# Differential attention in the order of own-row work: attention weights times rows of x, then the value weights; rows of x and mem turned on TensorE; another order of the blocks

## The chip, the cores and the metric

One Trainium2 chip, all 8 NeuronCores, one launch of one program without exchange between the cores. The metric is the device time of the slowest core in microseconds (us). Each core computes 32 of the 256 output rows and streams all the weights it needs from HBM for itself.

## The reference, cut to what matters

```python
hn = rmsnorm(x, norm_mix_g);  z = hn @ w_in            # 256 x 2048 times 2048 x 5120
u, v = gelu(z[:, :1024]), gelu(z[:, 1024:2048])        # gating part, 8 heads
q, k = rmsnorm(z[:, 2048:3072]), rmsnorm(z[:, 3072:4096])
vd = z[:, 4096:]                                        # values of 8 heads of 128
a  = softmax(q0 k0^T + bias) - lam * softmax(q1 k1^T + bias)    # per head, causal
out_diff = rmsnorm(a @ vd) * 0.8                        # a: 8 x 256 x 256
h = x + concat(gate(u, v), out_diff) @ w_out
h = h + cross_attention(rmsnorm(h), rmsnorm(mem), w_cq, w_ckv, w_co)    # 4 heads of 512, 256 rows of mem
h = h + peer(rmsnorm(h), peer_wq, keys, U, V)           # 8 heads, top 16 of 128 x 128 experts, rows of U and V gathered
```

For a head, `a @ vd = a @ (hn @ Wd) = (a @ hn) @ Wd`. The kernel before computes it in the first way, with `vd` for all 256 rows; the kernel after in the second, for 32 rows.

## The kernel before

**Blocks, units, tiles.** Every projection is cut in blocks of 512 output columns, named by a letter and a number: k, q, v, d, u from `w_in` (two each: keys, queries, gating v, values of the attention, gating u), o0 to o3 from `w_out`, c0 to c3 (keys of mem) and y0 to y3 (values of mem) from `w_ckv`, x0 to x3 from `w_cq`, w0 to w3 from `w_co`, p0 to p3 from `peer_wq`. A block has 8 units (`UNITS`), each two chunks of 128 of the 2048 contraction rows. Two units make one DMA of 1 MB, called a tile here.

**Two kinds of work.** k, v, d and c need all rows (v one half of them) and go as split work (`SPLIT`): ScalarE rounds a unit's weights into `w_hi` (L444), VectorE takes the rest `w_lo` (L612), and TensorE makes for each chunk and each half of the rows three matmuls of 128x512 (L941 to L943): 12 in a unit, 6 for v. Their stationary operands are `hn_hi` and `hn_lo`, made by L453 and L617 from transposed x (for k, v, d), later from transposed mem (for c). The other blocks are own-row work: 32 rows, L951, one fp32 matmul of 128x512 a chunk into the column group `k % 4`, four column groups in turn. The result of an own-row block is copied to `y` and turned (L971).

**Order.** `SEGMENTS` is the order of tiles, written by hand; both the DMA stream of SyncE and the walk of all engines follow it:

```python
SEGMENTS = ("k0 q0 " * 4, "k1 q1 v0 " * 4, "d0 v1 u0 " * 4, "d1 d1 u1 d1 u1 d1 u1 u1", "c0 c0 o0 o1 c0 o0 o1 c0 o0 o1 o0 o1",
            "c1 o2 o3 " * 4, "c2 x0 x0 c2 x0 x0 c2 x1 x1 c2 x1 x1", "c3 x2 x2 c3 x2 x2 c3 x3 x3 c3 x3 x3",
```

then y0 to y3, w0 to w3, p0, p1, a pause of four steps of two, p2, p3. Small work is hung on these steps: `side(name, r)` runs on each engine r + 1 units after the last unit of the block `name`. So the scores of the attention stand at q1 + 14 (L1016), its softmax at 15 to 19, the turned weights `aT` at 22 and 23 (L1023), and the product of `aT` and `vd` at d1 + 1 (L1030). Each x block has such a chain: turn at 2, mean at 5 (L1063), scores at 7 (L1073), softmax at 8, turn at 10 (L1078), and for x1 and x3 the products with the rows of mem at 12 and 14 (L1090).

**The ring.** `raw` holds 20 units, 10 tiles. SyncE issues a tile (L338) when the one ten places before it has been used (L328). In the ring stand also four parts of transposed x (`x_parts`, 512 KB each) beside k0, and four of transposed mem (`mem_parts`) beside c0; `mem` by rows comes with d0 into `memr`.

**The end.** After p1 the chosen experts' rows are fetched by GpSimd, 64 gathers of 1 MB in 9 places (L427), multiplied with x on VectorE (L730) and summed on TensorE (L1123).

## Time and profile before

| | |
|---|---|
| time, median of 3 runs | 681.31 us (679.57 to 718.53) |
| profiled execution | 679.98 us; span 678.1 us on core 7, the spans of the cores 669.8 to 678.1 |
| TensorE busy | 483.4 us (71%), 2512 matmul records |
| VectorE, ScalarE, GpSimd busy | 281.3, 178.8, 123.2 us |
| DMA | 219.04 MB, mean 323 GB/s; 150.93 MB on SyncE's queue, 67.69 on GpSimd's |
| chain that ended last | DMA 45%, TensorE 40%, VectorE 6%, ScalarE 3% |

Time is in us from the span's start. TensorE's busy time is an interval from the start to the modelled end of each matmul, and these overlap: a split matmul has a record of about 0.4 us, but one starts every 0.23. An fp32 matmul of 32 or 128 columns of weights has two records. So costs are read from starts, not from busy time.

### The profile page before, as it was taken

To read this page: it belongs to the slowest core of one execution; us is meant where nothing else is said; L and a number is where in the kernel's file an instruction comes from. 1 tells how busy PE (TensorE), PEld (TensorE's weight loads), DVE (VectorE), ACT (ScalarE), POOL (GpSimd) and SP (SyncE) were. 2 spreads that over 40 slices of the span, in tenths; PEclk is the share of its full clock that TensorE was granted. 3 is DMA by queue.
4 is the path that set the end of the run, shared out by engine and by line. 5 is a ranking of instruction groups with operands and counts; after the bars stand their busy time and mean duration, and the time that the engine had idled before them with its cause. 6 is when DMAs were issued, how large, how long until landed. Compare 5 with 4: busy or idle time off the path is not lost.

```text
span 678.1 us, 6540 instructions; the slowest of 8 cores (669.8 to 678.1 us)
## 1 busy us (share of the span) xinstructions
PE 483.4 (71%) x2512; PEld 274.0 (40%) x2512; DVE 281.3 (41%) x440; ACT 178.8 (26%) x283; POOL 123.2 (18%) x134
## 2 busy tenths in 40 slices
PE   1899997999997999999999777674253333333333
PEld 1557765776664757657746221131140000000000
DVE  2784567544553334353131000015658434343333
ACT  3445455582643233254040100112011000000000
POOL 4562020010000101000000001003634523532310
PEclk9899998999898899999999855777566555555555
DMA  7999999998779999999889999999999999999996
GB/s 243 336 337 318 326 339 345 338 339 285 218 237 321 338 347 336 340 334 325 319 258 344 346 348 340 327 340 339 345 344 340 328 335 337 338 345 335 326 338 249
DMA packets 31199, 219.04 MB, mean 323 GB/s; under 512 B 3757, under 2 KB 3765, under 8 KB 5312
## 3 DMA queue, kind: packets, MB, share of 16 engines
q1 hardware_dynamic: 21600, 150.93, 66.4%
q0 software_dynamic: 9568, 67.69, 29.3%
q8 instruction: 20, 0.33, 0.2%
q14 instruction: 11, 0.09, 0.0%
HBM read 218.34 MB, written 0.27 MB: 322 GB/s over the span
## 4 chain that ended last, share of the span: by engine, by line
DMA 45%; PE 40%; DVE 6%; ACT 3%; issue 3%; POOL 1%; SPq 1%; POOLq 0%; ACTq 0%; DVEq 0%
DMA place<-in_peer_v,index 18%; DMA raw<-in_peer_wq 9%; PE ps L951 8%; PE ps L941 7%; PE ps L942 7%; PE ps L943 7%; DMA raw<-in_w_in 4%; DMA raw<-in_w_co 4%; DMA third<-in_peer_u,index 3%; DMA raw<-in_x_parts 3%; PE ps L971 2%; DMA third<-in_peer_v,index 2%; PE ps L1090 2%; PE ps L1123 2%; DMA raw<-in_w_ckv 2%
## 5 line engine op out<-in xcount | busy, mean ns | idle before, releaser
L612 DVE TENSOR_TENSOR w_lo<-raw,w_hi 128x1024 fp32r<-128x1024 f32 x80 | 100.0, 1262 | 105.5 <-ACT w_hi L444 105.2
L941 PE MATMUL ps<-w_hi,hn_hi 128*128 128x512 f32 x288 | 119.9, 416 | 20.0 <-DVE w_lo L612 19.9
L942 PE MATMUL ps<-w_lo,hn_hi 128*128 128x512 f32 x288 | 115.5, 401 | 0.0
L943 PE MATMUL ps<-w_hi,hn_lo 128*128 128x512 f32 x288 | 115.1, 400 | 0.0
L444 ACT ACTIVATE w_hi<-raw 128x1024 fp32r<-128x1024 f32 x80 | 83.5, 1056 | 114.1 <-PE ps L943 61.5
L951 PE MATMUL ps<-raw,hg 128*32 128x512 f32 x384 | 68.8, 677 | 14.0 <-DMA raw<-in_peer_wq 10.9
L941 PEld LDWEIGHTS ps<-w_hi,hn_hi 128*128 128x128 f32 x288 | 56.1, 195 | 52.3 <-DVE w_lo L612 24.4
L1123 PE MATMUL ps<-place,picked 128*32 128x512 f32 x120 | 28.4, 1027 | 49.4 <-DMA place<-in_peer_v,index 45.1
L943 PEld LDWEIGHTS ps<-w_hi,hn_lo 128*128 128x128 f32 x288 | 55.9, 194 | 12.6
L942 PEld LDWEIGHTS ps<-w_lo,hn_hi 128*128 128x128 f32 x288 | 56.0, 194 | 10.7
L590 ACT ACTIVATE act_u<-act_u 128x1 f32<-128x1 f32 x32 | 6.5, 203 | 184.8 <-DVE act_u L730 184.8
L951 PE MATMUL ps<-raw,stat 128*32 128x512 f32 x256 | 44.3, 795 | 14.1 <-DMA raw<-in_w_co 13.4
L410 POOL TENSOR_TENSOR sqo<-h 128x128 f32<-128x128 f32 x8 | 3.6, 455 | 277.1 <-DVE h L676 277.1
L971 PE MATMUL ps<-four,y 128*128 128x32 f32 x192 | 31.0, 311 | 27.9 <-ACT y L468 27.9
L971 PEld LDWEIGHTS ps<-four,y 128*128 128x128 f32 x192 | 29.4, 232 | 48.5 <-issue 48.1
L730 DVE CUSTOM_DVE_ANT_0 place<-place,memr 128x2048 f32<-128x2048 f32 x14 | 32.2, 2300 | 36.2 <-DMA place<-in_peer_u,index 36.2
L730 DVE CUSTOM_DVE_ANT_0 second<-second,memr 128x2048 f32<-128x2048 f32 x12 | 27.5, 2291 | 29.3 <-DMA second<-in_peer_u,index 29.3
L1123 PE MATMUL ps<-second,picked 128*32 128x512 f32 x72 | 16.9, 1007 | 31.9 <-DMA second<-in_peer_v,index 28.3
L468 ACT ACTIVATE y<-ps 128x512 f32<-128x512 f32 x24 | 14.1, 593 | 83.4 <-PE ps L951 83.4
L1123 PEld LDWEIGHTS ps<-place,picked 128*32 128x32 f32 x120 | 3.7, 138 | 72.8 <-DVE picked L900 45.2
L617 DVE SCALAR_TENSOR_TENSOR hn_lo<-raw,smalls,hn_hi 128x256 fp32r<-128x256 f32 x32 | 21.5, 731 | 24.8 <-ACT hn_hi L453 24.8
L951 PEld LDWEIGHTS ps<-raw,hg 128*32 128x32 f32 x384 | 12.2, 115 | 37.6 <-issue 23.7
(210 smaller groups left out, 474.5 us busy)
## 6 DMA issues: line engine op xcount, KB each, us to landing
raw<-in_w_in SPq DMA_DIRECT2D x40, 1024.0 KB, 23.4
raw<-in_w_ckv SPq DMA_DIRECT2D x32, 1024.0 KB, 13.0
raw<-in_w_out SPq DMA_DIRECT2D x16, 1024.0 KB, 10.4
raw<-in_w_cq SPq DMA_DIRECT2D x16, 1024.0 KB, 16.0
raw<-in_w_co SPq DMA_DIRECT2D x16, 1024.0 KB, 23.7
raw<-in_peer_wq SPq DMA_DIRECT2D x16, 1024.0 KB, 29.1
raw<-in_x_parts SPq DMA_DIRECT2D x4, 512.0 KB, 16.6
memr<-in_mem SPq DMA_DIRECT2D x1, 2048.0 KB, 28.9
```

The costliest lines, as they stand in the source:

```text
L444: act.activation(w_hi[:, n % NH], raw[:, i % RAW], ACT.Copy).then_inc(hi_done, 1)
L468: act.activation(y[:, TURN[name] % 2], ps[bank][:], ACT.Copy).then_inc(evac, 1)
L612: TT(w_lo[:, i % RAW], raw[:, i % RAW], w_hi[:, NTH_UNIT[b, r] % NH].bitcast(F32), ALU.subtract).then_inc(lo_done, 1)
L617: ins = STT(hn_lo[:, k], raw[:, i % RAW, c * TOK:(c + 1) * TOK], smalls[:, gain + k:gain + k + 1], hn_hi[:, k].bitcast(F32), ALU.mult, ALU ...
L730: dve.tensor_tensor_reduce(row, row, x4, 1.0, 0.0, ALU.mult, ALU.add, act_u[:, n:n + 1]).then_inc(dotted, 1)
L941: pe.matmul(o, sh, wh, start=(k == 0), stop=False)
L942: pe.matmul(o, sh, wl, start=False, stop=False)
L943: ins = pe.matmul(o, sl, wh, start=False, stop=(k == KC - 1))
L951: ins = pe.matmul(ps[bank][q], s, raw[:, i % RAW, kk * NB:(kk + 1) * NB], start=(k < 4), stop=(k >= KC - 4))
L971: ins = pe.matmul(ps[4][:, c * OWN:(c + 1) * OWN], y[:, a % 2, c * P:(c + 1) * P], four[:], start=True, stop=True)
L1090: ins = pe.matmul(ps[5][:, at:at + 2 * OWN], memr[:, m, k * P:(k + 1) * P], pT[:, m], start=(m == 0), stop=(m == 1))
L1123: ins = pe.matmul(ps[0][OWN * s:OWN * (s + 1)], picked[:, n % 4], slots[i % SLOTS][:, s * NB:(s + 1) * NB], start=False, stop=(n == PICKS ...
```

## The change

The attention's output is made as (weights x rows of x) x value weights. After `aT`, 32 matmuls (q1 + 24 to 31) multiply the untransposed rows of x, kept in `natural`, by `aT` for all 8 heads at once; ScalarE and VectorE write the result, scaled, to `seen`. Blocks d0 and d1 are own-row work then: for each chunk four matmuls, one a head, with 128 columns each, into four column groups. Their result is turned and normed as before. `w_hi`, `w_lo` and `vd` for d go.

x comes by rows, 4 x 512 KB (`x_rows`, outside of the ring), and mem by rows, 2 x 1 MB, into the same `natural`, issued by GpSimd once the 32 matmuls are done. Both are transposed on TensorE into PSUM (`turn_rows`, 32 transposes each), from where L453's and L617's successors read them. `x_parts` and `mem_parts` go, and with them the mixed ring. The sum of squares of mem moves from v1 + 1 to 5 to c0's own steps. The order of blocks is another. Waits and side steps are moved to fit.

```diff
-AFTER = 24
+AFTER = 34
...
-SEGMENTS = ("k0 q0 " * 4, "k1 q1 v0 " * 4, "d0 v1 u0 " * 4, "d1 d1 u1 d1 u1 d1 u1 u1", "c0 c0 o0 o1 c0 o0 o1 c0 o0 o1 o0 o1",
-            "c1 o2 o3 " * 4, "c2 x0 x0 c2 x0 x0 c2 x1 x1 c2 x1 x1", "c3 x2 x2 c3 x2 x2 c3 x3 x3 c3 x3 x3",
-            *(f"{b} " * 4 for b in ("y0", "y1", "y2", "y3", "w0", "w1", "w2", "w3", "p0", "p1", "pause", "p2", "p3")))
+SEGMENTS = ("k0 " * 4, "k1 q0 q1 " * 4, "v0 v1 " * 4, "u0 u1 " * 4, "d0 d1 d0 d1 c0 d0 c0 d1 c0 d0 c0 d1",
+            "o0 o1 c1 " * 4, "o2 c2 o3 " * 4, "c3 x0 x0 c3 x0 x0 c3 x1 x1 c3 x1 x1",
+            *(f"{b} " * 4 for b in ("x2", "x3", "y0", "y1", "y2", "y3", "w0", "w1", "w2", "w3", "p0", "p1", "pause", "p2", "p3")))
...
-OWN_BLOCKS = [b for b in ORDER if b[0] in "quoxywp"]
+OWN_BLOCKS = [b for b in ORDER if b[0] in "qudoxywp"]
...
-    BANK[_b] = 5 if _b == "k0" else 0 if _b[0] in "kdc" else 2 + sum(o[0] not in "kdc" for o in BANK) % 2
+    BANK[_b] = 5 if _b == "k0" else 0 if _b[0] in "kc" else 2 + sum(o[0] not in "kc" for o in BANK) % 2
...
-PART = {"x": 4, "m": 4}
 WIDE = 2
+STREAM = [(b, r) for b, r in SCHEDULE if r % WIDE == 0]
+PLACE = {(b, r + j): WIDE * i + j for i, (b, r) in enumerate(STREAM) for j in range(WIDE)}
...
+SPLIT = "kcv"
+SPLITS = []
 for _b, _r in SCHEDULE:
-    if _r % WIDE == 0:
...
+        mem_squares = second[:, 0:2048].rearrange("p (k c) -> p k c", c=P)
...
+        seen = second[:, 2048:6144].rearrange("p (k n) -> p k n", n=DIFF_H * OWN)
...
+        natural = sb("natural", [P, 2 * D])
+        rows_of = natural[:].rearrange("p (k m c) -> p k m c", m=2, c=P)
+        x4 = natural[:, 0:D]
+        keysT = natural[:, D:2 * D].rearrange("p (a k) -> p a k", k=NK)
...
-        LAST_HN = max(AT[b, UNITS - 1] for b in ORDER if b[0] in "kdv")
+        LAST_HN = max(AT[b, UNITS - 1] for b in ORDER if b[0] in "kv")
+
+        MEM_FROM = AT["d1", 3]
...
+            return ps[r % 4 if kind == "x" else 5 + r % 2]
...
+            for i, (b, r) in enumerate(STREAM):
+                if i >= RAW // WIDE:
+                    b0, r0 = STREAM[i - RAW // WIDE]
+                    sp.wait_ge(used, AT[b0, r0 + WIDE - 1] + 1)
+                if b == "k0":
+                    j = r // WIDE
+                    sp.dma_start(natural[:, 1024 * j:1024 * (j + 1)], x_rows[j]).then_inc(x_in[j], 16)
+                name, first = SOURCE[b[0]]
+                at = PLACE[b, r] % RAW
...
+            for j in range(4):
+                part = slice(1024 * min(j, 1), 1024 * min(j, 1) + 1024)
+                x_ = natural[:, 1024 * j:1024 * (j + 1)]
+                pool.wait_ge(x_in[j], 16)
+                g.run(pool.tensor_tensor(squares[:, part], x_, x_, ALU.mult))
                 if j:
-                    pool.wait_ge(x_squared, j + 1)
-                    g.run(pool.tensor_tensor(squares[:, 0:part], squares[:, 0:part], squares[:, at:at + part], ALU.add))
...
+            pool.wait_ge(seen_ps, 8)
+            for j in range(2):
+                pool.dma_start(natural[:, D * j:D * (j + 1)], mem[j]).then_inc(mem_in[j], 16)
...
+                        act.wait_ge(x_turned if kind == "x" else mem_turned, r + 1)
...
+                if name == "c0" and r in (2, 3):
+                    m = r - 2
+                    if m == 0:
+                        act.wait_ge(v_sum, 1)
+                        act.wait_ge(k_turned, 4)
+                        act.wait_ge(mem_in[0], 16)
+                        act.wait_ge(mem_in[1], 16)
+                    st.run(act.activation(mem_squares, rows_of[:, :, m], ACT.Square, accum_out=mss[:, m:m + 1]))
+                if name == "c0" and r == 4:
+                    root(rsm[:], mss, 1.0 / D).then_inc(mem_root, 1)
...
+                    for kt in range(2):
+                        ins = act.activation(aT[:, kt].rearrange("p h t -> p (h t)"), ps[5][:, kt * TOK:(kt + 1) * TOK], ACT.Copy, scale=rsx[:, kt:kt + 1])
+                    ins.then_inc(aT_out, 1)
+                if name == "q1" and r in (24, 26, 28, 30):
+                    act.wait_ge(seen_ps, r - 24 + 1)
+                    for c in range(PAIR):
+                        k = PAIR * (r - 24) + c
+                        ins = act.activation(seen[:, k], ps[5][:, c * TOK:(c + 1) * TOK], ACT.Copy, scale=smalls[:, G_MIX + k:G_MIX + k + 1])
+                    ins.then_inc(seen_out_a, 1)
...
+                if name == "q1" and r in (25, 27, 29, 31):
+                    dve.wait_ge(seen_ps, r - 24 + 1)
+                    for c in range(PAIR):
+                        k = PAIR * (r - 24) + c
+                        ins = TS(seen[:, k], ps[6][:, c * TOK:(c + 1) * TOK], smalls[:, G_MIX + k:G_MIX + k + 1], None, ALU.mult)
+                    ins.then_inc(seen_out_d, 1)
+                if kind == "d" and r == 2:
+                    dve.tensor_copy(qT[:, 4 * b:4 * b + 4], turned_in(name)).then_inc(d_turned, 1)
...
+            def turn_rows(kind, r):
+
+                for c in range(PAIR):
+                    k = PAIR * r + c
+                    if kind == "x":
+                        pe.wait_ge(x_in[k // 4], 16)
+                    else:
+                        pe.wait_ge(mem_in[k // 8], 16)
+                    for m in range(2):
+                        at = c * TOK + m * P
+                        ins = pe.transpose(turned_bank(kind, r)[:, at:at + P], rows_of[:, k, m], ident[:])
+                ins.then_inc(x_turned if kind == "x" else mem_turned, 1)
...
+                if kind == "d":
+                    pe.wait_ge(seen_out_d if r % 2 else seen_out_a, r // 2 + 1)
...
+                    elif kind == "d":
+
+                        for n in range(4):
+                            head = 4 * b + n
+                            ins = pe.matmul(ps[bank][OWN * n:OWN * (n + 1), 0:P], seen[:, k, head * OWN:(head + 1) * OWN],
+                                            raw[:, i % RAW, kk * NB + n * P:kk * NB + (n + 1) * P], start=(k == 0), stop=(k == KC - 1))
...
+                if name in ("k0", "c0") and r + 2 < UNITS:
+                    turn_rows("x" if kind == "k" else "m", r + 2)
+                if u == MEM_FROM:
+                    for n in range(2):
+                        turn_rows("m", n)
...
-                    for h in range(DIFF_H):
-                        for kt in range(2):
-                            ins = pe.matmul(ps[6][:, h * OWN:(h + 1) * OWN], vd[:, kt, h * P:(h + 1) * P], aT[:, kt, h],
-                                            start=(kt == 0), stop=(kt == 1))
-                    ins.then_inc(o_ps, 1)
...
+                if name == "q1" and r in range(24, 32):
+                    n = r - 24
                     pe.wait_ge(aT_out, 1)
-                    pe.wait_ge(evac, NUM["d1"] + 1)
-                    for h in range(DIFF_H):
-                        for kt in range(2):
-                            ins = pe.matmul(ps[6][:, h * OWN:(h + 1) * OWN], vd[:, kt, h * P:(h + 1) * P], aT[:, kt, h],
-                                            start=(kt == 0), stop=(kt == 1))
-                    ins.then_inc(o_ps, 1)
-                if name == "d1" and r == 2:
+                    if n >= 2:
...
+                if name == "d1" and r == 3:
...
-                    if b == 0:
-                        pe.wait_ge(o_ready, 1)
-                    else:
+                    if b:
                         pe.wait_ge(c_out_a, b)
                         pe.wait_ge(c_out_d, b)
-                    if b >= 2:
-                        pe.wait_ge(x_exp, 2 * b - 3)
...
+            pe.wait_ge(ident_in, 1)
+            for n in range(2):
+                turn_rows("x", n)
...
```

## Rows read from the trace of the kernel before

**Rows 1.** The page: span, and GB/s in 40 slices of 16.95 us.

```profile
span 678.1 us, 6540 instructions; the slowest of 8 cores (669.8 to 678.1 us)
GB/s 243 336 337 318 326 339 345 338 339 285 218 237 321 338 347 336 340 334 325 319 258 344 346 348 340 327 340 339 345 344 340 328 335 337 338 345 335 326 338 249
```

**Rows 2.** Timeline of SyncE: start, length, count of DMAs issued.

```profile
365.22 7.95 SPq L338 DMA_DIRECT2D raw<-in_w_co  x4
```

**Rows 3.** Timeline of TensorE: its start, k0's end, y0's start, y2's start.

```profile
13.83 0.80 PE L941 MATMUL ps<-w_hi,hn_hi 128*128 128x512 f32 x1 [13.83 <-DVE w_lo L612]
...
48.05 1.05 PE L951 MATMUL ps<-raw,hg 128*32 128x512 f32 x4
...
344.67 0.62 PE L951 MATMUL ps<-raw,vd 128*32 128x512 f32 x2
...
369.26 1.44 PE L951 MATMUL ps<-raw,second 128*32 128x512 f32 x6
```

**Rows 4.** DMA issues: engine, count, KB each, median us to landing.

```profile
memr<-in_mem SPq DMA_DIRECT2D x1, 2048.0 KB, 28.9
...
bias<-toep_rows POOLq DMA_DIRECT2D x8, 64.0 KB, 8.8
...
place<-in_peer_u,index POOLq DMA_INDIRECT x14, 24.2
```

**Rows 5.** Stretches: length, PE, PEld, DVE, ACT, POOL busy, PEclk, DMA, GB/s.

```profile
140.00:160.00 20.00, 20.00 (x102) 14.93 (x102) 10.66 (x12) 15.86 (x24) 1.90 (x1) 1.00 0.90 309
...
180.00:200.00 20.00, 19.27 (x95) 14.00 (x92) 14.06 (x23) 13.19 (x22) 0.00 (x0) 0.99 0.71 231
...
240.00:260.00 20.00, 18.25 (x100) 12.43 (x99) 7.81 (x14) 7.25 (x10) 0.90 (x2) 1.00 0.99 339
```

**Rows 6.** Timeline of TensorE: one round of c1, o2, o3.

```profile
229.23 1.92 PE L951 MATMUL ps<-raw,stat 128*32 128x512 f32 x16
231.08 0.50 PE L941 MATMUL ps<-w_hi,hn_hi 128*128 128x512 f32 x1
...
236.76 1.92 PE L951 MATMUL ps<-raw,stat 128*32 128x512 f32 x16
```

**Rows 7.** Timeline of TensorE: transposes, scores, aT, attention's output, h into PSUM.

```profile
108.62 1.03 PE L999 MATMUL ps<-ident,second 128*128 128x128 f32 x8
...
121.69 3.61 PE L1016 MATMUL ps<-second 128*128 128x256 f32 x16
...
138.98 1.89 PE L1023 MATMUL ps<-sel,logit 128*128 128x64 f32 x16
...
173.04 3.73 PE L1030 MATMUL ps<-aT,vd 128*128 128x32 f32 x32 [0.45 <-ACT vd L480]
...
505.62 2.90 PE L1117 MATMUL ps<-ident,h 128*32 128x128 f32 x26
```

**Rows 8.** Groups by form: busy us, mean ns, idle before them.

```profile
L612 DVE TENSOR_TENSOR w_lo<-raw,w_hi 128x1024 fp32r<-128x1024 f32 x80 | 100.0, 1262 | 105.5 <-ACT w_hi L444 105.2
...
L617 DVE SCALAR_TENSOR_TENSOR hn_lo<-raw,smalls,hn_hi 128x256 fp32r<-128x256 f32 x32 | 21.5, 731 | 24.8 <-ACT hn_hi L453 24.8
...
L453 ACT ACTIVATE hn_hi<-raw,smalls 128x256 fp32r<-128x256 f32 x32 | 13.6, 497 | 11.6 <-DMA raw<-in_x_parts 11.6
...
L951 PEld LDWEIGHTS ps<-raw,hg 128*32 128x32 f32 x384 | 12.2, 115 | 37.6 <-issue 23.7 <-DMA raw<-in_peer_wq 5.5 <-DVE hg L668 3.4
```

**Rows 9.** Timeline of TensorE: u0's first and second tile.

```profile
100.43 1.06 PE L951 MATMUL ps<-raw,hg 128*32 128x512 f32 x8
...
117.80 1.07 PE L951 MATMUL ps<-raw,hg 128*32 128x512 f32 x8
```

**Rows 10.** Timeline of TensorE: after o1's end, first c2 matmul, first c3 matmul.

```profile
219.31 1.92 PE L971 MATMUL ps<-four,y 128*128 128x32 f32 x8
...
256.45 0.48 PE L941 MATMUL ps<-w_hi,hn_hi 128*128 128x512 f32 x1
...
294.92 0.50 PE L941 MATMUL ps<-w_hi,hn_hi 128*128 128x512 f32 x1
```

More of the change, by code:

```diff
@@ L150, in run, with hybrid_layer @@
         self.settle()
-def hybrid_layer(nc, x_parts, mem_parts, x_own, mem, small, onehot, rel_bias, w_in, w_ckv, w_out, w_cq, w_co, peer_wq,
+def hybrid_layer(nc, x_rows, x_own, mem, small, onehot, rel_bias, w_in, w_ckv, w_out, w_cq, w_co, peer_wq,
                  keys, peer_u, peer_v, out):
@@ L239, in hybrid_layer @@
         ps = [ctx.enter_context(nc.psum_tensor(f"ps{i}", [P, NB], F32)) for i in range(8)]
[L242 removed]
+        raw_in = [sem(f"raw_in{s}") for s in range(RAW // WIDE)]
         hi_done, lo_done, used, evac = sem("hi_done"), sem("lo_done"), sem("used"), sem("evac")
@@ L969, in turn @@
                 pe.wait_ge(evac, NUM[name] + 1)
-                for c in range(4):
+                if kind == "d":
+                    ins = pe.transpose(ps[4][:, 0:P], y[:, a % 2, 0:P], ident[:])
+                for c in range(0 if kind == "d" else 4):
                     ins = pe.matmul(ps[4][:, c * OWN:(c + 1) * OWN], y[:, a % 2, c * P:(c + 1) * P], four[:], start=True, stop=True)
@@ L978, in side @@
                 if name == "k0":
-                    if r == 0:
-                        pe.wait_ge(consts, 1)
-                        pe.wait_ge(x_sums, 1)
-                        for m in range(2):
-                            ins = pe.matmul(ps[7][:, m:m + 1], squares[:, m * P:(m + 1) * P], ones_d[:, 0:1], start=True, stop=True)
-                        ins.then_inc(x_mean, 1)
                     if r == 1:
@@ L989, in side @@
                         pe.wait_ge(own_sums, 1)
-                        pe.wait_ge(x_norm, 1)
-                        pe.matmul(ps[7][:, 32:32 + OWN], ones_d[:], sqo[:, 0], start=True, stop=True).then_inc(x_mean, 1)
+                        pe.matmul(ps[7][:, 32:32 + OWN], ones_d[:], sqo[:, 0], start=True, stop=True).then_inc(own_mean, 1)
                 if name == "k1" and r in (11, 13):
@@ L1089, in side @@
                             for m in range(2):
-                                ins = pe.matmul(ps[5][:, at:at + 2 * OWN], memr[:, m, k * P:(k + 1) * P], pT[:, m], start=(m == 0), stop=(m == 1))
+                                ins = pe.matmul(ps[5][:, at:at + 2 * OWN], rows_of[:, k, m], pT[:, m], start=(m == 0), stop=(m == 1))
                         ins.then_inc(x_ctx, 1)
@@ L1143, in transposed, with by_chunk, pieces @@
         return x.T.reshape(KC, P, -1).transpose(1, 0, 2)
-    def parts(x, kind):
-        return np.ascontiguousarray(transposed(x).reshape(P, -1, 1, PART[kind] * TOK).transpose(1, 0, 2, 3))
+    def by_chunk(x):
+        return x.reshape(2, P, KC, P).transpose(1, 2, 0, 3).reshape(P, -1)
+    def pieces(x, many):
+        return np.ascontiguousarray(by_chunk(x).reshape(P, many, -1).transpose(1, 0, 2))
     x, mem = a["x"][0], a["mem"][0]
     shared = {
-        "mem_parts": parts(mem, "m"), "mem": np.ascontiguousarray(mem.reshape(2, P, D).transpose(1, 0, 2)),
+        "mem": pieces(mem, 2),
         "w_in": projection(a["w_in"][0]), "w_ckv": projection(a["w_ckv"][0]), "w_out": projection(a["w_out"][0]),
@@ L1177 @@
         assert small.shape[1] == SMALL
-        maps.append({**shared, "x_parts": parts(x[np.concatenate(chunks)], "x"), "x_own": np.ascontiguousarray(transposed(x[P * chunk + own])),
+        maps.append({**shared, "x_rows": pieces(x[np.concatenate(chunks)], 4), "x_own": np.ascontiguousarray(transposed(x[P * chunk + own])),
                      "small": np.ascontiguousarray(small), "onehot": (np.arange(BUCKETS + 1)[:, None] == bucket[None, :]).astype(np.float32)})
```

197 lines of the change are left out of this document (78 added, 119 removed).

## The prediction

> **What bounds the kernel now.** I read the slices of the page first. The transfers move some 338 GB/s in the full slices and fall short in four places: the first slice, slices 10 to 12 (285, 218, 237 GB/s), slice 20 (258) and the last [rows 1]. Against 340 GB/s the slices from 1 to 21 lack 573 GB/s-slices, and 573 / 340 x 16.95 us = 28.6 us; without the 4.8 us of the start that is 24 us in which the transfer engines had nothing to do. From slice 22 to 39 none is under 326. So the kernel is two kernels. Up to about 369 us a transfer may only start when TensorE has freed its place in the ring, ten tiles (1 MB each) ahead; afterwards the transfers run without a break to the end. A change can win only by bringing forward the last moment at which the ring waits for TensorE, or by moving fewer bytes if nothing waits any more.
>
> That moment is read from the issues of SyncE: the four w0 tiles of peer work are issued from 365.22 to 373 us, paced by the y0 and y1 tiles ten places ahead [rows 2]. On TensorE the last y1 tile ends and y2 begins at 369.3 us [rows 3]. I call a tile's number in the stream j, so y1's last is 96. Unhindered, tile j would start at about 13 + 3.1 (j - 1) us (1.049 MB / 338 GB/s = 3.1 us; 2.8 MB of x and small inputs first), plus 12.4 us for mem and mem_parts, 2.1 MB each [rows 4]. For tile 106 that is 351 us, against the 369 at which its place came free: 18 us of lag, the larger part of the 24. From 220 to 380 us TensorE is hardly idle (18.3 of 20 us in its worst stretch), and in 140 to 200 us, where DMA is down to 231 to 309 GB/s, it is busy 19.3 to 20 of 20 us [rows 5]. The path is TensorE's, from 13.83 us, its first matmul [rows 3], to 369.3 us.
>
> **The rates of that path.** A round of the c1 block (one split tile and two own-row tiles) takes 236.76 - 229.23 = 7.53 us; the two own-row tiles take 1.85 of it (the split tile's first matmul comes that much behind), so a split tile costs 5.7 us, an own-row tile 0.93, a v tile (half the matmuls) 2.85 [rows 6].
>
> **What goes.** d0 and d1 as split work: 8 tiles x 5.7 = 45.5 us, and the 32 small matmuls of L1030, 3.7 us [rows 7]. With them go 16 units of w_hi on ScalarE and of w_lo on VectorE, 1.26 us each [rows 8]. That was under TensorE's 2.85 us per unit, so this counts nothing in the sum. mem_parts, 2.1 MB or 6.2 us of DMA, goes too: it is worth nothing while TensorE is late, and 6.2 us only if TensorE is no longer late.
>
> **What comes.** (a) The 32 products of attention weights and rows of x, 128x256: the 8 score matmuls of the same shape take 3.6 us [rows 7], so 0.45 each and 14.4 in all. (b) 64 transposes of 128x128 on TensorE: 8 take 1.03 us [rows 7], so 8.2 us. Half of them lie in k0, where TensorE waits for VectorE anyway; I count the 4.1 of mem, up to 8.2 at most, none at least. (c) d as own-row work: per tile 16 matmuls with 128 moving columns instead of 4 with 512. Never seen here. From below it costs an own-row tile, 0.93 us; from above one record after the other as in L1117 (26 records of 128 columns in 2.90 us, the last one's own 0.4 included, so 0.1 us each [rows 7]), 32 records, 3.2 us. I take 2.0, nearer to the lower row because that one has the four column groups in turn as d will: 16 us, from 7.5 to 26.
>
> On the column groups the rows show 8 records of 512 columns in 0.93 us [rows 6], where the first two alone already last 0.62 from start to end [rows 3], so four run together. The Trainium skill (TensorEngine Tiling (Array Packing), Key Properties) says that tiles operate independently and load weights and multiply in parallel; by it d would sit at the lower end and the path be 8 us shorter. It enters as part of the second rival.
>
> **The walk through the new order**, as times at which TensorE is through with a block. k0: it took 34.2 us from 13.83 to 48.05 with three q0 tiles in between [rows 3]; without these 31, and it starts 1 us later for the first transposes: 46. k1 q0 q1, 12 tiles: 4 x 7.53, and 2 for turns and means: 78. v0 v1: 8 x 2.85 = 22.8, 7 for the k transposes, means and scores, and 7 of stalls, since the same side chain on VectorE and ScalarE cost 7 in the round 100.43 to 117.80, which should have taken 10.5 [rows 9]: 115. Then the wait that matters: the u tiles (7.4 us) can't cover the chain scores, softmax, weights, aT, and now the 32 products stand behind it. From the scores' start to aT's was 17.3 us before (121.69 to 138.98) [rows 7], paced partly by the steps between; I take 13, then 2 for aT, 1 for its copy, 2 for the gating waiting for v, and 8 steps of 0.45 x 4 + 0.49: 148. Next d and c0: mem is issued only now, by GpSimd, because it overwrites the rows of x. Four d tiles (8 us) cover its first half, if that lands in about 8 us; then transpose, ScalarE 1, VectorE 1.5 + 1.3 [rows 8], 4 us of idle TensorE with some of the next tile at the lower clock: the first c0 tile ends at 148 + 20. The other three with their transposes and four d tiles: 3 x 5.45 + 3 + 8, rounded 27: 195 (tile 44). Before, TensorE had done k, q, v, d, u, c0, o0 and o1 by 219.3 [rows 10]; after it does so by about 205, 14 less.
>
> From there the work is the same, in another order. o0 o1 c1: 33.5; o2 c2 o3: 36.7, as from 219.3 to 256.0 (c2 begins at 256.45 after its wait); c3 x0 x1: 38.9, as from there to 294.9 [rows 10]. Then x2, x3, y0 and y1 without a c block among them: before, the chain of x3 beside y0 and y1 took 24.4 us (344.9 to 369.3 [rows 3]); twice such a stretch, with x2's small parts and 4 us of naked waits for the softmax: 52.7. Sum 161.8, and tile 96 is done at 356.8 (195 + 161.8) instead of 369.3: 12.5 us earlier. The new unhindered start of tile 106 is 345 us, so the ring is still late and the whole 12.5 counts. Span 678.1 - 12.5 = 665.6, and with the 1.9 us around it (679.98 - 678.1) 667.5; the profiled run lies 1.3 under the median of 681.31. A measurement of this kernel tells 2% from no change; 2% below the median is 667.7. My number lies on that edge.
>
> **Rivals.**
> First, the transfers are the end of it: TensorE gains 18 us or more up to tile 96, so that only the bytes count. Span 678.1 - 18 - 6.2 = 654, time 656. For it: d at 0.93 a tile (8.6 less), fewer stalls in v; against it: x1 to x3 exposed.
>
> Second, the mem transfer is late. mem before took 28.9 us for 2 MB on SyncE's queue, a gather on GpSimd's queue 24.2 us for 1 MB in a full queue, and 64 KB still 8.8 [rows 4]. If the first half takes 24 instead of 8 while TensorE has 8 us of d, c0 starts up to 16 later: tile 96 at 370 to 373, time 681 to 685, no change. Against it: at 148 the ring is nearly drained, because TensorE is late. The Trainium skill (DMA: Bandwidth & Descriptors, Queues, rings and completion order) has each DMA engine take turns between the queues; by it mem gets at least half the rate beside SyncE's tiles, 6.2 us for its first MB, and this rival falls.
>
> Third, slower: the column groups of d don't overlap and each record also shows its weight load. The load is 0.11 us (L951 [rows 8]), the record 0.1: 32 x 0.21 = 6.8 us a tile, 54 instead of 16, more than the 45.5 that split work cost. Tile 96 at 395, time 705. It decides from 2.0 + 12.5 / 8 = 3.6 us a tile on; beyond 5.3 it is slower by over 2%. For it only that no row has this form; against it that L951's loads of the same width hide today.
>
> That the change doesn't do what it says is out: the bytes and the matmul counts will show.
>
> **How the numbers follow.** The forecast, between 660 and 675, has 0.52; the first rival (654 to 660) 0.22; the second (675 to 685) 0.18; the third (over 690) 0.08. The forecast's own bounds: d 7.5 to 26 us around 16 gives -8.5 to +10. Range 654 to 681: it leaves out the third rival and about half of the second. Faster by over 2% (under 667.7): the first rival and half of the forecast, 0.48; slower by over 2% (over 695): 0.07; the rest 0.45.
>
> **What would show it.** DMA bytes 216.9 MB. L1030's successor matmuls 32 at 0.45 us; d tiles about 2 us each. TensorE idle just before the first c0 matmul, released by hn_lo. w_co's first issues at about 353 us instead of 365, and no DMA gap after. The gap of slices 10 to 12 smaller and later, another between c3 and y2. Wrong if TensorE stalls in v or u by over 10 us more than counted, if PE's clock is down to 0.5 for long in the u blocks, or if mem lands over 15 us after its issue.

## The result, and the profile after

The changed kernel takes 673.69 us (median of 4 runs, 672.04 to 673.99) against 681.99 for the kernel before (median of 4, 679.57 to 718.53, in the same session): ratio 0.9883, 95% interval 0.9854 to 0.9912. That is 8.3 us or 1.2% less: inside the range of 654 to 681, in the forecast's own case (660 to 675), 6.2 us above its number. It is short of the 2% from which the prediction would have called the kernel faster. The profiled execution took 672.04 us, with a span of 670.2 on core 2. Where the cores of one launch are granted different clocks below, times are compared between cores of like clock.

The page of the kernel after: span, granted clock and GB/s in 40 slices of 16.76 us, and the bytes.

```profile
span 670.2 us, 6699 instructions; the slowest of 8 cores (661.1 to 670.2 us)
...
PEclk9999989698999999999999557566556555555555
...
GB/s 239 337 341 318 330 330 340 342 191 253 317 280 318 342 341 337 341 330 337 348 342 340 334 339 340 345 343 334 330 342 338 344 344 323 339 347 338 342 329 201
DMA packets 30767, 216.95 MB, mean 324 GB/s; under 512 B 3709, under 2 KB 3717, under 8 KB 4752
```

The gap of 258 GB/s at 340 us [rows 1] has gone. The gap near the start of the attention has stayed; it now fills five slices from 134 to 218 us (191, 253, 317, 280, 318). Counted as time that the transfers fall short of 340 GB/s, all slices but the first and the last lack 24.4 us before and 20.4 after, the last 4.5 before and 6.8 after. With 2.09 MB fewer at 340 GB/s, 6.1 us, the balance is -6.1 - 4.0 + 2.3 = -7.8 us, and the span shrank by 7.9. By this account most of the gain goes with the bytes of `mem_parts`, which the prediction held to be worth nothing while TensorE is late (late: behind the moment at which an unhindered transfer could start). The account says where the time is, not what each edit alone would give.

TensorE's path was shortened all the same. Timeline of SyncE (start, length, count), core 2 of the kernel after, the answer to [rows 2]:

```profile
350.37 7.95 SPq L330 DMA_DIRECT2D raw<-in_w_co  x4
```

Timeline of TensorE, same core, the answers to [rows 3], then to [rows 7 and 9] for the stretch from scores to d:

```profile
12.87 0.79 PE L965 MATMUL ps<-w_hi,hn_hi 128*128 128x512 f32 x1 [4.49 <-DVE w_lo L609]
...
50.44 1.06 PE L981 MATMUL ps<-raw,hg 128*32 128x512 f32 x8
...
83.49 1.92 PE L1007 MATMUL ps<-four,y 128*128 128x32 f32 x8 [4.03 <-DVE eights L757]
...
109.51 3.61 PE L1045 MATMUL ps<-second 128*128 128x256 f32 x16
...
114.43 3.63 PE L981 MATMUL ps<-raw,hg 128*32 128x512 f32 x28
120.56 2.00 PE L1052 MATMUL ps<-sel,logit 128*128 128x64 f32 x16 [2.51 <-DVE logit L813]
...
124.16 3.62 PE L1037 MATMUL ps<-smalls,second 128*128 128x32 f32 x16
...
129.56 3.65 PE L1062 MATMUL ps<-aT,natural 128*128 128x256 f32 x8
133.15 1.05 PE L981 MATMUL ps<-raw,hg 128*32 128x512 f32 x4
134.13 1.99 PE L1062 MATMUL ps<-aT,natural 128*128 128x256 f32 x8
...
154.31 1.08 PE L972 MATMUL ps<-raw,second 128*32 128x128 f32 x32
...
163.19 1.55 PE L933 MATMUL ps<-ident,natural 128*128 128x128 f32 x8 [4.04 <-DMA natural<-in_mem]
167.17 0.77 PE L965 MATMUL ps<-w_hi,hn_hi 128*128 128x512 f32 x1 [2.43 <-DVE w_lo L609]
...
197.28 1.08 PE L972 MATMUL ps<-raw,second 128*32 128x128 f32 x32
...
354.45 1.44 PE L981 MATMUL ps<-raw,second 128*32 128x512 f32 x6
```

The y2 block is reached at 354.45 instead of 369.26, 14.8 us earlier, and the span gained 7.9. The difference was given back before it could count. Stretches of core 2 after (length, busy PE, PEld, DVE, ACT, POOL, PEclk, DMA share, GB/s):

```profile
120.00:140.00 20.00, 19.44 (x77) 11.57 (x77) 4.79 (x8) 2.82 (x8) 0.00 (x0) 0.74 0.85 300
140.00:160.00 20.00, 19.15 (x202) 13.10 (x200) 3.57 (x9) 4.57 (x8) 1.16 (x2) 1.00 0.61 203
160.00:180.00 20.00, 14.38 (x90) 11.58 (x91) 8.22 (x12) 7.24 (x13) 0.00 (x0) 0.83 0.98 317
180.00:200.00 20.00, 19.22 (x176) 14.73 (x175) 12.44 (x20) 15.71 (x24) 0.00 (x0) 1.00 0.89 276
...
340.00:360.00 20.00, 20.00 (x162) 12.22 (x160) 2.87 (x7) 2.79 (x7) 0.00 (x0) 1.00 1.00 340
```

From 340 to 360 us the transfers run at 340 GB/s while TensorE works without a pause. In the kernel before the same stretch had the DMA at a share of 0.88:

```profile
340.00:360.00 20.00, 19.15 (x126) 8.57 (x124) 6.58 (x20) 9.32 (x18) 0.00 (x0) 1.00 0.88 270
```

So the moment at which the ring last starves has moved from y0, y1 to the c0 block. What the new chain of waits shows there, core 2 after (start, length, what):

```profile
151.64 1.94 PE ps L1062 x8
153.58 0.29 issue
153.87 9.28 DMA natural<-in_mem
163.15 0.04 issue
163.19 0.71 PE ps L933 x4
```

The chain reads: all 32 products, then the first MB of mem, then the transposes, then `hn_lo` and `w_lo`, then c0: a serial chain of 13.3 us from 153.9 to 167.2, of which four d tiles cover some 5.

### The profile page after: what moved, and what is told of

Same layout as the page of the kernel before. It is cut to its first block, busy times and chain, and to the rows that moved or that the text cites. A ratio compares the mean times of both kernels' runs of the same rounds, so it can differ in the third digit from the quotient of the medians.

```text
span 670.2 us, 6699 instructions; the slowest of 8 cores (661.1 to 670.2 us)
## 1 busy us (share of the span) xinstructions
PE 471.8 (70%) x2670; PEld 263.2 (39%) x2670; DVE 259.5 (39%) x435; ACT 160.1 (24%) x266; POOL 119.9 (18%) x127
## 2 busy tenths in 40 slices
DMA packets 30767, 216.95 MB, mean 324 GB/s; under 512 B 3709, under 2 KB 3717, under 8 KB 4752
## 4 chain that ended last, share of the span: by engine, by line
PE 45%; DMA 40%; DVE 6%; issue 4%; ACT 3%; POOL 2%; SPq 0%; POOLq 0%; DVEq 0%; ACTq 0%
DMA vd<-in_peer_u,index 14%; PE ps L981 10%; DMA raw<-in_peer_wq 8%; PE ps L965 8%; PE ps L967 7%; PE ps L966 7%; DMA raw<-in_w_co 5%; DMA place<-in_peer_v,index 4%; DMA third<-in_peer_u,index 3%; DVE w_lo L609 3%; PE ps L1062 3%; PE ps L1118 2%; DMA third<-in_peer_v,index 2%; PE ps L1007 2%; DMA natural<-in_mem 1%
## 5 line engine op out<-in xcount | busy, mean ns | idle before, releaser
L609 DVE TENSOR_TENSOR w_lo<-raw,w_hi 128x1024 fp32r<-128x1024 f32 x64 | 81.4, 1282 | 65.5 <-ACT w_hi L434 64.4
L965 PE MATMUL ps<-w_hi,hn_hi 128*128 128x512 f32 x224 | 94.8, 423 | 10.4 <-DVE w_lo L609 10.3
L966 PE MATMUL ps<-w_lo,hn_hi 128*128 128x512 f32 x224 | 90.1, 402 | 0.0
L967 PE MATMUL ps<-w_hi,hn_lo 128*128 128x512 f32 x224 | 89.9, 401 | 0.0
L434 ACT ACTIVATE w_hi<-raw 128x1024 fp32r<-128x1024 f32 x64 | 67.5, 1058 | 60.6 <-PE ps L967 50.1
L965 PEld LDWEIGHTS ps<-w_hi,hn_hi 128*128 128x128 f32 x224 | 43.8, 196 | 32.7 <-DVE w_lo L609 11.5
L967 PEld LDWEIGHTS ps<-w_hi,hn_lo 128*128 128x128 f32 x224 | 43.6, 194 | 10.1
L730 DVE CUSTOM_DVE_ANT_0 place<-place,natural 128x2048 f32<-128x2048 f32 x14 | 32.1, 2292 | 35.0 <-DMA place<-in_peer_u,index 35.0
L730 DVE CUSTOM_DVE_ANT_0 second<-second,natural 128x2048 f32<-128x2048 f32 x12 | 27.5, 2291 | 30.4 <-DMA second<-in_peer_u,index 30.4
L470 ACT ACTIVATE y<-ps 128x512 f32<-128x512 f32 (+1 forms) x26 | 14.8, 570 | 99.6 <-PE ps L981 99.6
L614 DVE SCALAR_TENSOR_TENSOR hn_lo<-ps,smalls,hn_hi 128x256 fp32r<-128x256 f32 x32 | 14.0, 479 | 37.8 <-ACT hn_hi L444 37.8
L418 POOL DMA_INDIRECT place<-in_peer_u,index x14 | 17.4, 1246 | 56.7 <-PE ps L981 33.2
## 6 DMA issues: line engine op xcount, KB each, us to landing
raw<-in_w_in SPq DMA_DIRECT2D x40, 1024.0 KB, 17.3
```

What stands on the lines that cost most here:

```text
L418: pool.indirect_dma_start(out=slots[i % SLOTS], out_offset=None, in_=peer_u if kind == "u" else peer_v, in_offset=bass.IndirectOffsetOnAxi ...
L434: act.activation(w_hi[:, n % NH], raw[:, PLACE[b, r] % RAW], ACT.Copy).then_inc(hi_done, 1)
L470: act.activation(y[:, TURN[name] % 2, 0:cols], ps[bank][:, 0:cols], ACT.Copy).then_inc(evac, 1)
L609: TT(w_lo[:, at], raw[:, at], w_hi[:, NTH_UNIT[b, r] % NH].bitcast(F32), ALU.subtract).then_inc(lo_done, 1)
L730: dve.tensor_tensor_reduce(row, row, x4, 1.0, 0.0, ALU.mult, ALU.add, act_u[:, n:n + 1]).then_inc(dotted, 1)
L965: pe.matmul(o, sh, wh, start=(k == 0), stop=False)
```

## The experiments

**How they are compared.** In these sessions some cores of most launches had a mean granted clock of 0.74 to 0.76 (a record of the products takes 437 ns there instead of 379), and they set the median times. So beside the medians I compare the cores whose mean clock in the profiled run is 0.77 or more, called full-clock cores, by two intervals: span less the start of the first product (P), and span less the start of the last one (Q). Q leaves out what the products cost; both leave out everything before. For the kernel after Q is 515.3 us in the first session (8 cores, 513.2 to 517.0) and 514.4 in c1 (4 cores), so differences under about 1.5 us are noise, and single cores of this one kernel lie between 512.8 and 517.0. Q is not quite free of what happened before it: four of these 12 cores lost clock ahead of the products (see e10) and have a mean Q of 516.5, the other eight 514.2. Where that bears on a reading, cores are compared with their like. e8, e9, e10 and c2 ran on another chip than the other experiments, where the kernel after was not run unchanged; e10, which leaves the path alone where the clock stays up, has a Q of 514.0 and a P of 535.9 there, near c1's.

| run | median us (runs) | cores | mean span | P | Q |
|---|---|---|---|---|---|
| after, first session | 673.69 (4) | 8 | 665.7 | 537.9 | 515.3 |
| c1, the kernel after again | 684.22 (4) | 4 | 663.8 | 536.6 | 514.4 |
| e1, first half of mem earlier | 685.08 (4) | 2 | 665.2 | 534.5 | 511.1 |
| e2, and its transposes earlier | 680.31 (6) | 2 | 658.0 | 529.0 | 506.4 |
| e5, and products in pairs | 674.44 (4) | 2 | 655.0 | 527.8 | - |
| e9, e5 with the old order of c | 684.85 (6) | 6 | 659.2 | 531.7 | - |
| e4, 8.2 us more TensorE at c0 | 691.83 (4) | 6 | 674.8 | 545.4 | 522.5 |
| e3, 8.2 us more TensorE at y0 | 703.87 (4) | 4 | 666.2 | 538.7 | 516.0 |
| e7, 2.1 MB copied before c0 | 683.39 (5) | 4 | 670.0 | 540.2 | 517.4 |
| e8, 2.1 MB copied at w0 | 695.47 (5) | 7 | 678.5 | 548.9 | 525.9 |
| e10, wait before aT filled | 679.99 (5) | 6 | 662.6 | 535.9 | 514.0 |
| e6, kernel before, 8.2 us more at y0 | 718.65 (5) | | | | |
| c2, kernel before again | 703.38 (6) | 6 | 672.4 | | |

(e5 and e9 regroup the products, so Q doesn't compare there. The eighth core of e8, at 0.763, is left out of its row; its Q is 529.9.) The kernel before, run beside them, had medians of 712.56 (e1 to e4), 712.57 (c1, e5 to e7) and 713.68 us (c2, e8 to e10), with some cores at a mean clock of 0.70 to 0.73, where none of c1's was; the fastest of these took 694.34, 694.79 and 695.54. The theory is that after the change the transfers last starve, that is wait for a place in the ring, at c0 (A in the expectations); the main rival is the prediction's own step, that TensorE is still late at y0 and y1.

**e3 and e4: the same TensorE work at two places.** 36 matmuls of the split form that nobody reads, at y0's or at c0's first tiles.

```diff
+                if (name, r) == ("y0", 0):          # e3;  e4: ("c0", 4), bank 7, other moving operand
+                    for _ in range(36):
+                        pe.matmul(ps[1][:], hn_hi[:, 0, 0:P], w_hi[:, 0, 0:NB], start=True, stop=True)
```

> 36 more matmuls of 128x512 on TensorE ahead of y0's first, at 0.227 us each 8.2 us, their result unused. Theory A: TensorE is about 6 us ahead of the point where tile 106 could start (354 us against 345 plus the 15 lost at c0), so 0 to 2 us longer, 673.7 to 676. Theory B: the full 8 us, 682. Theory C: 0.

> The same 36 matmuls (8.2 us at the full clock) inside c0, ahead of its unit 4. Theory A: the full 8 us, 682, and the transfers' gap between 134 and 218 us longer by as much. Theory B: also 8 us, since the path of TensorE runs through both places. Theory C: 0. Together with the run before, A is 0 to 2 there and 8 here, B 8 and 8, C 0 and 0.

Measured: at c0 Q rose by 8.1 us against c1; at y0 by 1.6 against c1 and 0.7 against the first session, about nothing. Five of e4's six cores had lost clock ahead of the products, and against such cores the rise is 6.3 us, 6.5 on the sixth: most of the 8.2, not surely all. For e3 the same comparison gives 0.1 and 1.1. The runs of e3 scatter from 686.8 to 723.5; the two nearest to c1's 682.8 to 684.9 took 686.8 and 689.2, some 4 us more, and there cores of lower clock end last. Stretches of e3, core 6 (span 659.4, with the 8.2 us in it):

```profile
320.00:340.00 20.00, 19.58 (x115) 12.07 (x118) 3.12 (x9) 6.35 (x10) 0.00 (x0) 1.00 0.92 307
340.00:360.00 20.00, 20.00 (x163) 12.22 (x155) 2.88 (x7) 2.22 (x6) 0.00 (x0) 1.00 0.96 330
```

and the stretch of e4, core 6, that holds the added work:

```profile
180.00:200.00 20.00, 20.00 (x124) 16.32 (x122) 6.20 (x9) 10.27 (x14) 0.00 (x0) 1.00 0.50 184
```

Eight us more of TensorE at c0 halve the transfers there; at y0 they leave 307 and 330 GB/s. TensorE had about 7 us in hand at y0 on the cores with full clock. On the cores of lower clock the contrast is weaker: Q rose by 3.1 us at y0 (520.5 to 523.6, four cores) and by 5.5 at c0 (526.0, two cores). The first session, in which the prediction was measured, had only full-clock cores in its profiled run.

**e6 and c2: the kernel before.** e6 is e3's edit in the kernel before, at y0's third tile; c2 is that kernel unchanged.

> The kernel before with 36 more matmuls of 128x512 (8.2 us) on TensorE ahead of y0's fifth unit, result unused. If in the kernel before the ring's last late moment is at x3, y0 and y1, as the prediction read it, the full 8 us on top of the kernel before, a ratio of 1.012. If that moment is c0's in this kernel as well, 0.

> The kernel before, unchanged, with a profile on this chip. On the chip of the first two sets the kernel before took 712.6 us and the changed one 684.2, 4.0% less, against 1.2% less on the chip of the prediction. If that is TensorE's granted clock (mean 0.745 to 0.75 on most cores there, 0.77 to 0.79 on the first chip), the kernel before loses more to it because more of its path is TensorE's: its span should grow over 678 us by about the seconds that split matmuls lose at the lower clock, and its transfers should show gaps at c3 to y1 as well as before c0. If the chip is one with the full clock, 680 us.

Measured: 718.65 us against 712.57, 6.1 of the 8.2 us come through. Sorted by the mean clock of the core, over all runs of that session: two cores at 0.79 and 0.80 had 679.1 us against 674.0 for four of the kernel before, and those between 0.71 and 0.735 had 715.1 (22 cores) against 708.0 (32). So in the kernel before y0 did lie on the path, as the prediction read it; the change itself took it off. c2's profiled run, 695.03 us, is near its fastest. Its six cores of full clock had a mean span of 672.4, against 663.8 for c1's four: 8.6 us, the same gain as in the first session. The two other cores had 691.8 and 693.2. On core 0 the transfers fall short from 300 to 360 us, most in the middle of it:

```profile
320.00:340.00 20.00, 20.00 (x101) 13.28 (x99) 4.04 (x6) 4.91 (x8) 0.00 (x0) 0.81 0.56 172
```

c1's four cores of that kind had a mean of 679.4, so by these the gain is 13 us. The fastest executions of the second session give 11 to 12 us (694.79 against 682.78 and 683.75, 1.7%). Its medians differ by 28 us (712.57 to 684.22), but they compare cores of the kernel before at 0.70 to 0.73 with cores at 0.745 to 0.76, and that difference of clock is not shown to be an effect of the change. So the change gained 8 to 9 us on full-clock cores and more on cores of lower clock. That the kernel before loses more to a lower clock because more of its path lies on TensorE rests on e6 and on this row; it was not varied by itself.

**e1, e2 and e5: shorten the chain before c0.** e1 lets GpSimd issue the first MB of mem after four of the eight product steps, since these have read its place; e2 also hangs the first transposes of mem two units earlier; e5 also makes the products in four steps of two instead of eight.

```diff
-            pool.wait_ge(seen_ps, 8)
             for j in range(2):
+                pool.wait_ge(seen_ps, 4 * (j + 1))      # e1
...
-        MEM_FROM = AT["d1", 3]
+        MEM_FROM = AT["d1", 1]                          # e2
...
-                if name == "q1" and r in range(24, 32):
-                    n = r - 24
+                for n in (r - 25, r - 24) if name == "q1" and r in (25, 27, 29, 31) else ():   # e5
```

> The first half of mem is issued after 4 of the 8 steps of products instead of after all 8. Theory A (the ring's last late moment lies at c0, tiles 37 to 54; after 218 us TensorE has some 7 us in hand): TensorE's 4.0 us of idle before the transposes of mem goes and the first c0 matmul comes about 4 us earlier, so the time falls by about 4 us against the changed kernel's 673.7, to 669.5. Theory B (as the prediction had it: the last late moment is at y0 and y1): also 4 us less. Theory C (the transfers lose time elsewhere, at the tail or in their rate): no change, 673.7.

> As the run before, and the first transposes of mem stand after two d tiles instead of four, so that the work of ScalarE and VectorE on the first hn and w units lies beside two d tiles. Theory A: another 2 us, 667.5, since 2.4 us of idle between transposes and first c0 matmul are then covered by 2 us of d. Theory B: the same. Theory C: no change.

> The changed kernel once more, as the measure for the other runs on this chip. Cores at a mean granted clock above 0.775: span less the time of the first product matmul 538 us, as in its first profile (535.1 to 540.6 on eight cores).

> As e2 (first half of mem early, transposes after two d tiles), and the 8 steps of products stand two by two between two u units each, not one by one. A u unit between two steps takes 0.98 us, two together as a tile 0.98 as well, so 8 units in pairs save 4 x 0.98 = 3.9 us of TensorE before c0. Theory A (the ring's last late moment is c0's): 3.9 us less than e2, whose undisturbed cores had a span 529.0 us after the first product matmul: 525. If other tiles have become the last late moment by then (y0 and y1, as theory B has it for the changed kernel itself), less is passed on: 527 to 529.

Measured: e1 lowers Q by 3.3 us on both kinds of cores (514.4 to 511.1, two cores; 520.5 to 517.2, six); its median, 685.08 against 684.22, does not resolve that. e2 lowers Q by 8.0 on its two full-clock cores, and by 4.9 on the six others; median -3.9. Four and six were expected. Both of e1's full-clock cores had lost clock ahead of the products, and against such cores its gain is 5.3. TensorE in e2, core 5:

```profile
151.73 1.09 PE L933 MATMUL ps<-ident,natural 128*128 128x128 f32 x8
...
155.68 0.47 PE L965 MATMUL ps<-w_hi,hn_hi 128*128 128x512 f32 x1 [0.97 <-DVE w_lo L609]
```

The idle times of 4.04 and 2.43 us have become one of 0.97, and the transposes take 1.09 instead of 1.55. e5 has a median of 674.44 against 684.22, 9.8 us or 1.4% less, the fastest version tried on that chip, and P falls by 8.8 on its two full-clock cores and by 10.1 on the others. Its first product step on TensorE and its stretches, core 4 (span 653.6):

```profile
126.17 3.72 PE L1061 MATMUL ps<-aT,natural 128*128 128x256 f32 x16
129.82 1.06 PE L981 MATMUL ps<-raw,hg 128*32 128x512 f32 x8
```

```profile
120.00:140.00 20.00, 19.69 (x116) 13.37 (x116) 6.20 (x12) 4.14 (x10) 0.60 (x1) 1.00 1.00 342
140.00:160.00 20.00, 19.03 (x240) 16.02 (x237) 8.91 (x17) 10.05 (x17) 0.57 (x1) 1.00 0.98 338
160.00:180.00 20.00, 20.00 (x151) 16.07 (x149) 12.05 (x16) 14.59 (x22) 0.00 (x0) 1.00 1.01 341
180.00:200.00 20.00, 18.69 (x137) 12.12 (x139) 10.61 (x17) 7.24 (x11) 0.00 (x0) 1.00 1.00 341
```

None of these is under 338 GB/s; ahead of them, from 60 to 100 us, the core moved 322 and 311, so a gap of some 3 us is left in k and v. From 120 us on the transfers are the end on this core, and its span is near the 654 us that the prediction's first rival had worked out for that case. That fits with e5 adding only 1.2 us of P to e2 on full-clock cores, though its products take 17.3 and 19.1 us from first to last against 22.0 and 23.2 in e2, and 5.2 on the others, which are still late.

**e9: the old order of the c blocks on top of e5.** `d0 d1` four times, then `c0 o0 o1` and the rest as before, with the waits of the old order.

```diff
-SEGMENTS = ("k0 " * 4, "k1 q0 q1 " * 4, "v0 v1 " * 4, "u0 u1 " * 4, "d0 d1 d0 d1 c0 d0 c0 d1 c0 d0 c0 d1",
-            "o0 o1 c1 " * 4, "o2 c2 o3 " * 4, "c3 x0 x0 c3 x0 x0 c3 x1 x1 c3 x1 x1",
+SEGMENTS = ("k0 " * 4, "k1 q0 q1 " * 4, "v0 v1 " * 4, "u0 u1 " * 4, "d0 d1 " * 4, "c0 o0 o1 " * 4,
+            "c1 o2 o3 " * 4, "c2 x0 x0 c2 x0 x0 c2 x1 x1 c2 x1 x1", "c3 x2 x2 c3 x2 x2 c3 x3 x3 c3 x3 x3",
```

> As e5, with the order of the blocks after d as in the kernel before: c0 with o0 and o1, c1 with o2 and o3, c2 with x0 and x1, c3 with x2 and x3, instead of each c block 8 tiles earlier. TensorE's sum is the same up to y1. On cores with the full clock the transfers of e5 had no gap left (span 654), so no change there. On cores with the lower clock e5's gaps lie at c0 (slices 9 to 13); they should shrink and come back at c3 to y1: between 4 us less and 2 us more than e5 (674.4 on the chip of the first sets). If the new order of the blocks was what gained, this is 5 us or more slower.

Measured: P is 3.9 us above e5's, on six full-clock cores against two, where no change was expected, and 6.3 us above it on the cores of lower clock (544.7 against 538.1), outside of the 4 us less to 2 us more. The two runs are from different chips. A gap just ahead of y0, which starts at 322.6 us, is back. e9, core 3:

```profile
300.00:320.00 20.00, 20.00 (x129) 14.82 (x129) 3.26 (x8) 2.37 (x5) 0.00 (x0) 1.00 0.66 232
```

With the chain at c0 shortened, the new order of the c blocks is worth about 4 us, and without it the kernel starves again ahead of y0. In the kernel as changed the order's worth was not measured alone.

**e7 and e8: bytes before and after the starving.** Two copies of mem within HBM, 1 MB each, that nobody reads, issued by SyncE beside d0's first tile (e7) or w0's (e8).

```diff
+                if (b, r) == ("d0", 0):             # e8: ("w0", 0)
+                    for j in range(2):
+                        sp.dma_start(sink[j], mem[j]).then_inc(sunk, 16)
```

> The changed kernel with two DMAs of 1 MB from mem to a buffer in HBM that nothing reads, issued by SyncE ahead of the first d0 tile: the bytes that the change saved are put back before the gap. Theory A: the transfers wait for TensorE from 134 to 218 us by some 17 us anyway, so 0 to 2 us longer. A rival (the time is bytes over rate, and 2.1 MB less are 6.2 us of the 8 gained): 6 us longer.

> The changed kernel with the same two DMAs of 1 MB to an unread buffer in HBM, but issued ahead of the first w0 tile, where the transfers run without a gap. All theories: 2.1 MB at 338 GB/s, 6 us longer than the changed kernel (684.2 on the chip of the first sets, 673.7 on the prediction's). With e7 (the same bytes before the gap: no more time on the slowest core, 2.7 us on the cores with the full clock) it shows what place the bytes must have to count.

Measured: Q rose by 11.5 us in e8, where all theories had 6 (11.9 against e10 on the same chip), and by 3.0 in e7, three of whose four full-clock cores had lost clock ahead of the products (against such cores 0.9); the medians are 695.47 and 683.39 (c1: 684.22, e8 on the other chip). On the four cores of lower clock e7's Q did not rise (519.6 against 520.5). That 2.1 MB cost 11.5 us where 6.2 at 340 GB/s were expected was not foreseen. The trace shows the transfer engines busy and slow there; e8, core 2:

```profile
360.00:380.00 20.00, 8.22 (x60) 3.65 (x52) 0.58 (x2) 1.19 (x2) 0.00 (x0) 0.74 0.99 246
```

The kernel after had 340 GB/s in that stretch. By e8's measure three quarters of the copy vanish in the starving at c0 and one quarter at most comes through; after the last starving all of it counts. So what the bytes of `mem_parts` are worth by themselves stays open between these: they stood beside c0, and neither kernel was run with them alone added or removed.

**e10: fill the wait before aT.** Eleven unread split matmuls stand in the 2.51 us in which TensorE waits for the attention weights.

```diff
                 if name == "q1" and r == 22:
+                    for _ in range(11):
+                        pe.matmul(ps[1][:], hn_hi[:, 0, 0:P], w_hi[:, 0, 0:NB], start=True, stop=True)
                     pe.wait_ge(weights, 1)
```

> The changed kernel with 11 matmuls of 128x512 (2.5 us at the full clock, result unused) in TensorE's wait for the attention weights. Theory: of the eight cores of the changed kernel's first profile those whose clock fell there (first product matmuls at half rate, 3.6 us instead of 1.9 a step) are the slow ones, 670 against 661 us; with the wait filled the clock stays, the first step takes 1.9 us on all cores, and the span of the slowest core falls by 3 to 7 us. Rival (the spread has another cause, and the filler only delays): 0 to 1 us longer.

The reason for it: on core 2 after, the granted clock is 0.74 from 120 to 140 us, and the gating (3.62 us) and the first product step (3.65) take nearly twice what their like take later (1.99 for a product step): the lower level, 1.2 of 2.4 GHz. TensorE had waited the 2.51 us just before. On 4 of the 12 full-clock cores of the two runs of the kernel after this happened, and their mean span is 669.5 us; on the other 8 it is 662.8. Measured in e10: on all six full-clock cores the first product step took 1.99 us, and their mean span is 662.6 (658.9 to 665.9). TensorE of e10, core 2:

```profile
117.46 2.79 PE L1049 MATMUL ps<-w_hi,hn_hi 128*128 128x512 f32 x11
...
125.89 1.99 PE L1064 MATMUL ps<-aT,natural 128*128 128x256 f32 x8
```

So on these six the unneeded work kept the clock up, at no cost. On the two cores of lower clock it did not: their first product step took 3.04 and 3.24 us, the later ones 2.39. These two ended last, so the median, 679.99 on another chip than c1, says nothing of the 3 to 7 us expected for the slowest core. Of the 6.7 us between the two groups of the kernel after, 3.2 lie between `aT` and the first product (9.05 against 5.85 us: 1.6 in the gating, the rest in the two u units around it), 1.5 in the products (23.5 against 22.0) and 2 are not accounted for; two of e10's six still had a Q of 517.

## Why the prediction came out as it did

**What bounds the kernel now** was right as to the place: e6 shows y0 on the path of the kernel before.

**What goes and what comes.** The products: 1.93 us for four against 1.8, right. The transposes: eight in 1.09 us in e2, right, but 1.55 where they wait for mem. The d tile was mis-sized: 32 records in 1.0 us where 2.0 were taken, the lower bound of 0.93. By groups of the kernel after (busy us, mean ns):

```profile
L972 PE MATMUL ps<-raw,second 128*32 128x128 f32 x256 | 8.2, 275 | 0.0
L614 DVE SCALAR_TENSOR_TENSOR hn_lo<-ps,smalls,hn_hi 128x256 fp32r<-128x256 f32 x32 | 14.0, 479 | 37.8 <-ACT hn_hi L444 37.8
```

A record lasts 275 ns and 32 of them take 1.01 us (154.31 to 155.32), one each 32 ns, so several lie side by side. The Trainium skill (TensorEngine Tiling (Array Packing), Key Properties) says that tiles work independently; the trace agrees, and the third rival is out. Of the 8 us that this gave, the 4 of the first four d tiles did not shorten the way to c0, as these tiles stand beside the transfer of mem; the other four lie between c0's tiles, and that stretch took 23.3 us where 27 were taken.

**The walk.** k0 was done at 50 instead of 46: it took 37.6 us (12.87 to 50.44) against 31 counted, and began 1 us earlier than before, not later. v ended at 114.4, forecast 115, by errors that cancel: 4.0 us idle at 79.5 before the q turns, not counted, and 29.2 for v and its stalls against 37. The scores to aT took 11.0 (13). The terms that the prediction lists behind v add up to 151 from 115; its 148 takes the scores to begin some 3 us before v's end, which it does not say (they began 4.9 before it). Products done 153.6 instead of 148: gating 3.6 against 2, the first step 1.7 more, both by the lower clock, and 0.49 more for each of eight u units (133.15 to 134.13 is 0.98 for half an own-row tile, a whole one's time). First c0 tile done at 174.9, forecast 168; tile 44 at 198.2, forecast 195; y2 at 354.45, forecast 356.8. The 33.5 us for o0, o1 and c1, which the prediction takes from no row, came to about 34 (198.2 to 232.2).

**The step that failed** is the sentence "the ring is still late and the whole 12.5 counts". The prediction asked whether the ring is late at tile 106 and not where it is latest. By the prediction's own measure, 13 + 3.1 (j - 1), plus 6.2 for mem: tile 106 could start at 345 and got its place at 354, 9 us late; tile 54 could start at 183.5, and tile 44, whose place it takes, was done at 198.2: 14.7 late. The later lag (how long after its unhindered start a tile gets its place) is smaller, so the transfers ran full in between, and some 6 of the us that TensorE had won are lost there. The largest lag fell from 18 to 14.7, 3.3 us; with 6.2 for the bytes and 2.3 back at the tail that is 7.2, and 7.9 were measured. The walk held the numbers for this: its 195 for tile 44 makes 11.5 at tile 54, against 357 - 345 = 12 at tile 106. It had the two places about equal and never worked out the first; then the c0 chain ended 3 us later and y1 2 us earlier than it had them. e3 (about nothing at y0), e4 (most of it at c0) and e1, e2 (gain by shortening c0's chain) show the place. That the size came out in the stated range is luck in part: the term for bytes, put at nothing, and the term for TensorE, 12.5 where only 3.3 counted, erred against each other. These shares are worked out from the lags, not measured one by one.

**The rivals.** The first, transfers as the end, was not reached by this kernel but nearly by e5, with about its number (spans of 653.6 and 656.4). The second, mem late: the first MB took 9.3 us, not 24. Its mechanism is the one that holds the kernel back now, at a smaller price. The Trainium skill (DMA: Bandwidth & Descriptors, Queues, rings and completion order) has the queues served in turn; its 6.2 us as worked out in the prediction is under the 9.3 measured, while the slice in which it fell moved 253 GB/s in all, so the trace agrees as to the order of size only.

**The signs.** Bytes 216.95 MB, 216.9 forecast. w_co at 350.4, 353 forecast. No gap at y2. The wait before c0 was there, ended by mem and then by `w_lo`, not by `hn_lo` alone. The gap at the attention was to be smaller and later; it is larger and earlier, 341 GB/s-slices short in slices 9 to 13, from 134 us, against 300 in these slices before, where it began at 152 us. The forecast gap between c3 and y2 did not come.

## What to carry to other kernels

In a streamed kernel with a ring, write down the lag of every stage against the unhindered stream, not of the stage that is late now: only the largest lag costs time, and a gain past it is given back. Bytes ahead of the largest lag were cheap here (e7), bytes behind it cost in full (e8), so a change that moves the largest lag forward changes the price of everything behind it. A buffer that is refilled only when its last reader is through puts the transfer, transposition and conversion in series; refilling it by halves, and placing the first use earlier, gave 5 to 8 us here (e2).
